# Nine of eleven tiles of the gated product: turned by the DMA crossbar instead of by TensorE

## The chip, the cores and the metric

One core of a Trainium2 chip. A core has five engines with a queue of instructions each: TensorE (matmuls and transposes, called PE in the profile, its weight loads PEld), VectorE (DVE), ScalarE (ACT), GpSimd (POOL) and SyncE (SP), which here only issues DMAs. Sixteen DMA engines move data. Engines run side by side and wait for one another through semaphores. The metric is the device time of one execution in microseconds, the median of several.

## What is computed

One layer of an encoder on 256 tokens of 2048 channels, all in float32: a gated feed-forward block, a token mixer, and a second gated feed-forward block, each between two norms and with a residual. The change touches only the two feed-forward blocks:

```
def swiglu(h, w_gate, w_up, w_down):
    return (jax.nn.silu(h @ w_gate) * (h @ w_up)) @ w_down

h = swiglu(rmsnorm(x, ffn1_pre_g[l]), ffn1_w_gate[l], ffn1_w_up[l], ffn1_w_down[l])
x = x + 0.5 * rmsnorm(h, ffn1_post_g[l])
```

The hidden width is 5632. The product `silu(..) * (..)` comes out with tokens on the partitions. The matmul with `w_down` contracts over hidden channels, so the product has to be turned first, until hidden channels lie on the partitions.

## The kernel before

Each feed-forward block (f = 0, 1; b = U1, U2) has an up stage and a down stage. The up stage makes the hidden width in 11 tiles j of 512 columns, for two groups of 128 tokens (t = 0, 1).

Every float32 weight is split into two parts: ScalarE copies `raw` into a rounded high part `whi` (`hi`, L491), VectorE subtracts it and leaves `wlo` (`lo`, L892), and TensorE makes three matmuls of each pair (`three`, L1477 to L1479). A half is a load of 512 KB, two chunks of 128 weight rows by 512 columns; a tile j has 8 halves beside 4 blocks `s`. In a block two chunks of gate and up weights are combined by sums, so that 7 products take the place of 8 (`products`, L1717, three matmuls each at L1712 to L1714). A block needs two loads by SP (L304, L306), a split of its plain parts (`block_hi`, ACT L501; `block_lo`, DVE L925), sums on VectorE (`block_t`, L908 to L911; for s = 0 of tiles 2 to 10 by GpSimd, L425 to L428), and a split of the sums (`sum_hi`, ACT L512; `sum_lo`, DVE L932). The blocks use two areas of memory in turn, A and B. A load into an area waits for products of the block before last.

The order on each engine is written out by hand. TensorE, tile j: half 0, `products` s = 0, halves 1 and 2, `products` s = 1, halves 3 and 4, `products` s = 2, half 5, `products` s = 3, half 6, the transposes `hidden(f, j-1)`, half 7. ScalarE (`up_tile`, L632) and VectorE (L1119) follow the same order somewhat ahead. After the last block of a tile ScalarE copies one result (`U`, L655) and VectorE adds the products into place in eight additions (`combine`, L1064). Then ScalarE makes `silu` into `nat` (L597), and VectorE multiplies it in place with the other half (`gated`, L1061). `products` s = 0 of the next tile waits for `gated` of the first token group (`h_ok`), as it writes into banks that `gated` reads.

`nat` is turned one tile later. `hidden` (L1666) makes eight transposes of 128 by 128 (`transpose_tile`, L1647) into the PSUM banks 4 and 5, after six additions of `combine`, which read these banks. ScalarE copies both banks into `hT` at the tile's end (`hidden_out`, L559) and raises `h_ev`; the next `silu` waits for `h_tr`, since it overwrites `nat`. The last tile, j = 10, is turned in the down stage.

Of the kernel before, what the change touches and what calls it, by code (L numbers as in the profile page):

```python
# [16 lines left out]
P = 128  # L17
SEQ, D, FF = 256, 2048, 5632
TOK = SEQ // P
KC = D // P  # L20
FC = FF // P
NT = 512
FTILES = FF // NT
# [32 lines left out]
RORDER = (6, 4, 2, 3, 0, 1, 7, 5)  # L56
HORDER = (0, 1, 4, 2, 5, 6, 3, 7, 8, 9, 10)
HPLACE = {5: 4, 8: 5, 11: 6, 14: 3, 16: 7, 19: 8, 23: 9, 27: 10}
NS = len(PAIRS)
UP = 16 + 2 * PLAIN * (FTILES - 1)  # L60
NQ = NS * (FTILES - 1)
# [59 lines left out]
def build(nc, x_d, g1pre_d, w1g_d, w1u_d, w1d_d, g1post_d, mixpre_d, win_d, lb_d, gnorm_d,  # L121
          wpool_d, psc_d, wout_d, mixpost_d, g2pre_d, w2g_d, w2u_d, w2d_d, g2post_d, out_d):
    f32 = mybir.dt.float32
    f32r = mybir.dt.float32r
    i32 = mybir.dt.int32
    ACT = mybir.ActivationFunctionType
    AX = mybir.AxisListType
# [3 lines left out]
    def at(name, kib, shape, dt=f32):  # L131
        return nc.alloc_sbuf_tensor_at(name, shape, dt, offset=base + int(kib * K))
# [5 lines left out]
    wlo2 = at("wlo2", 72, [P, 2, 1024], f32r)  # L138
    whi2 = at("whi2", 80, [P, 2, 1024], f32r)
    hT = at("hT", 64, [P, FC, SEQ])  # L140
    hT_lo = at("hT_lo", 64, [P, FC, SEQ], f32r)
    hT_hi = at("hT_hi", 108, [P, FC, SEQ], f32r)
    sraw = [at("srawA", 16, [P, 7, NT]), at("srawB", 108, [P, 7, NT])]
# [15 lines left out]
    nat = at("nat", 200, [P, TOK, NT])  # L159
# [45 lines left out]
    with ExitStack() as ctx:  # L205
        ps = [ctx.enter_context(nc.psum_tensor(f"ps{i}", [P, NT], f32)) for i in range(8)]

        def sem(name):
            return ctx.enter_context(nc.semaphore(name))
# [5 lines left out]
        p_done, p1_ok, post_ok = sem("p_done"), sem("p1_ok"), sem("post_ok")  # L215
# [3 lines left out]
        h_ev = sem("h_ev")  # L219
# [6 lines left out]
        vcol_tr, vcol_ok = sem("vcol_tr"), sem("vcol_ok")  # L226
        silu_ok, h_ok = sem("silu_ok"), sem("h_ok")
        h_tr, h_hi, h_lo = sem("h_tr"), sem("h_hi"), sem("h_lo")
        y_done, y_free, y_sq = sem("y_done"), sem("y_free"), sem("y_sq")

        ms_ok, r_ok = sem("ms_ok"), sem("r_ok")
# [253 lines left out]
        def _(act):  # L485
# [7 lines left out]
            def half_hi(b, j, h):  # L493
                hi(b + 16 + 2 * PLAIN * (j - 1) + h)
# [9 lines left out]
            def sum_hi(f, j, s):  # L504

                q = NS * (j - 1) + s
                a = area(q)
                if s == 0 and j > 1:
                    act.wait_ge(s_tp, GQ * f + j - 1)
                else:  # L510
                    act.wait_ge(s_t, vector_sums(f, j, s))
                nc.scalar.activation(flat(shi[a][:, T2:T1 + 1, :]), flat(sraw[a][:, T2:T1 + 1, :]),  # L512
                                     ACT.Copy).then_inc(s_hi, 1)
# [30 lines left out]
            def unit_hi(step, g0, u):  # L544
# [7 lines left out]
                                               ACT.Copy, scale=vcol[:, g0 + k:g0 + k + 1])  # L552
                ins.then_inc(u_hi, 1)

            def hidden_out(f, j):

                for c in range(2):
                    act.wait_ge(h_tr, 2 * (FTILES * f + j) + 1 + c)
                    nc.scalar.activation(flat(hT[:, 4 * j + 2 * c:4 * j + 2 * c + 2, :]), ps[4 + c][:],  # L559
                                         ACT.Copy).then_inc(h_ev, 1)  # L560

# [27 lines left out]
            def silu(b, j):  # L589
                f, k = (0, 0) if b == U1 else (1, 4)  # L590
                act.wait_ge(w_used, b + 16 + 2 * PLAIN * j - 1)
                if j == 0:
                    act.wait_ge(r_ok, 7 if f else 1)
                else:
                    act.wait_ge(h_tr, 2 * (FTILES * f + j))
                for t in range(TOK):
                    nc.scalar.activation(nat[:, t, :], ps[t][:], ACT.Silu,  # L597
                                         scale=rr[:, k, t:t + 1]).then_inc(silu_ok, 1)
# [33 lines left out]
            def up_tile(b, j):  # L632

                f = 0 if b == U1 else 1
                pp = (FTILES - 1) * f + j - 1
                if j == 1:
                    silu(b, 0)
                block_hi(f, j, 1)
                half_hi(b, j, 2)
                sum_hi(f, j, 1)  # L640
                half_hi(b, j, 3)
                block_hi(f, j, 2)
                half_hi(b, j, 4)
                sum_hi(f, j, 2)
                half_hi(b, j, 5)
                half_hi(b, j, 6)
                block_hi(f, j, 3)
                sum_hi(f, j, 3)
                half_hi(b, j, 7)
                hi(b + 16 + 2 * PLAIN * j)  # L650
                if j < FTILES - 1:
                    block_hi(f, j + 1, 0)
                act.wait_ge(p_done, 7 * (NQ * f + NS * j - 1) + 1)
                act.wait_ge(post_ok, 8 * pp)
                nc.scalar.activation(U[0][:], ps[4][:], ACT.Copy).then_inc(p1_ok, 1)  # L655
                hi(b + 16 + 2 * PLAIN * j + 1)
                if j < FTILES - 1:
                    sum_hi(f, j + 1, 0)
                else:
                    hidden_hi(f, 0)  # L660
                silu(b, j)
                hidden_out(f, j - 1)
                if j == FTILES - 1:
                    d = b + UP
                    hidden_hi(f, 1)
                    hi(d + 2)
                    hi(d + 3)
                    hi(d + 4)
# [125 lines left out]
            for p in range(SPLIT, 8 * INTILES):  # L794
                t, h = p // 8, p % 8
# [675 lines left out]
        def _(pe):  # L1471
# [193 lines left out]

            def hidden(f, j):  # L1666
                pe.wait_ge(h_ok, 2 * (FTILES * f + j + 1))
                if j:
                    pe.wait_ge(h_ev, 2 * (FTILES * f + j))
                transpose_tile(nat, 0, (4, 5), h_tr, True)  # L1670

# [45 lines left out]
            def products(f, j, s):  # L1717

                q = NS * (j - 1) + s
                pe.wait_ge(s_lo, 2 * (NQ * f + q) + 2)  # L1720
                if q == 0:
                    pe.wait_ge(sprep_ok, 2 * f + 2)
                if s == 0:
                    pe.wait_ge(h_ok, 2 * (FTILES * f + j - 1) + 1)
                    if j >= 2:
                        pe.wait_ge(h_ev, 2 * (FTILES * f + j - 1))
                for n in (1, 6, 2, 7, 5, 4, 3) if s == NS - 1 else (1, 2, 5, 3, 6, 7, 4):
                    product(n, q, s == 0 and n in (1, 3, 5, 6, 7)).then_inc(p_done, 1)

# [19 lines left out]
            def up(b):  # L1749
                f = 0 if b == U1 else 1  # L1750
                first_tile(b)
                for j in range(1, FTILES):
                    half(b, j, 0)
                    if j == 1:
                        half(b, j, 1)
                        products(f, j, 0)
                    else:
                        products(f, j, 0)
                        half(b, j, 1)
                    half(b, j, 2)  # L1760
                    products(f, j, 1)
                    half(b, j, 3)
                    half(b, j, 4)
                    products(f, j, 2)
                    half(b, j, 5)
                    products(f, j, 3)
                    half(b, j, 6)
                    pe.wait_ge(post_ok, 8 * ((FTILES - 1) * f + j - 1) + 6)
                    hidden(f, j - 1)
                    half(b, j, 7)  # L1770

            def second_pair(d, b):
# [83 lines left out]
            for p in range(SPLIT, 8 * INTILES):  # L1856
                t, h = p // 8, p % 8
# [126 lines left out]
```

## Time and profile before

| | us |
|---|---|
| median of 3 runs (1766.95 to 1768.15) | 1767.25 |
| the profiled execution | 1766.58 |
| its span | 1764.8 |
| TensorE busy | 1752.6 (99%) |
| VectorE busy | 1451.4 (82%) |
| ScalarE busy | 960.2 (54%) |
| GpSimd busy | 148.4 (8%) |

Busy time is the union of an engine's instructions; instructions that issue a DMA or wait are not in it. Matmuls overlap, so a single one lasts longer than the distance to the next. The chain of waits is followed back from the last instruction to what released it. The two up stages lie at about 0 to 475 us and 1060 to 1525 us.

### The profile page before, as it was taken

The numbers are of one execution on the slowest core, as the hardware profiler recorded it, in microseconds if no ns is written. First come the engines' busy times: TensorE is split into PE (matmuls) and PEld (weight loads), VectorE is DVE, ScalarE is ACT, GpSimd is POOL, SyncE is SP. The second block draws the span as 40 slices with busy tenths as digits, with TensorE's granted clock in tenths as the row PEclk, the third lists the DMA queues.
The fourth block names the chain that finished last, engine by engine and source line by source line (L and its number), as shares of the span: only waits on it lengthen the run. The fifth ranks groups of instructions, "written<-read, shape, count | busy, mean of one in ns | idle before, by whom it ended". The sixth has DMA issues, their size and how long they took to land.

```text
span 1764.8 us, 20124 instructions
## 1 busy us (share of the span) xinstructions
PE 1752.6 (99%) x8012; PEld 1454.9 (82%) x8012; DVE 1451.4 (82%) x1439; ACT 960.2 (54%) x1027; POOL 148.4 (8%) x185
## 2 busy tenths in 40 slices
PE   9999999999999999999999999999999999999998
PEld 7888888888888888888888887888888888888886
DVE  6999999999887767755856558999999999987666
ACT  5655555555555445744444447555555555564543
POOL 0011111111000000260001000111111111000000
PEclk9999999999999999999999999999999999999999
DMA  8566666666566655765554655666666666565664
GB/s 287 185 204 201 200 200 203 201 206 202 179 211 197 205 196 194 223 184 167 162 149 139 213 175 189 203 198 200 205 208 194 201 205 206 186 199 191 206 203 154
DMA packets 155774, 345.36 MB, mean 196 GB/s; under 512 B 10569, under 2 KB 11153, under 8 KB 155297
## 3 DMA queue, kind: packets, MB, share of 16 engines
q1 hardware_dynamic: 154832, 339.79, 61.8%
q0 software_dynamic: 736, 4.26, 0.7%
q8 instruction: 63, 1.03, 0.2%
q14 instruction: 31, 0.25, 0.0%
q10 hardware_dynamic: 112, 0.03, 0.0%
HBM read 341.94 MB, written 2.10 MB: 195 GB/s over the span
## 4 chain that ended last, share of the span: by engine, by line
PE 96%; DMA 1%; DVE 1%; ACT 1%; issue 0%; SPq 0%; DVEq 0%; POOLq 0%; POOL 0%
PE ps L1477 22%; PE ps L1479 22%; PE ps L1478 22%; PE ps L1712 7%; PE ps L1713 7%; PE ps L1714 7%; PE ps L1786 2%; PE ps L1788 2%; PE ps L1789 2%; PE ps L1647 1%; PE ps L1890 1%; DMA raw<-in_ffn_w_down_dram 0%; DMA raw<-in_ffn_w_gate_dram 0%; PE ps L1573 0%; PE ps L1496 0%
## 5 line engine op out<-in xcount | busy, mean ns | idle before, releaser
L892 DVE TENSOR_TENSOR wlo<-raw,whi 128x1024 fp32r<-128x1024 f32 x440 | 541.3, 1249 | 159.6 <-ACT whi L491 158.3
L491 ACT ACTIVATE whi<-raw 128x1024 fp32r<-128x1024 f32 x440 | 456.2, 1056 | 270.2 <-DMA raw<-in_ffn_w_down_dram 152.4
L1477 PE MATMUL ps<-whi,xT_hi 128*128 128x512 f32 x1080 | 426.2, 395 | 0.7 <-DVE wlo L892 0.5
L1479 PE MATMUL ps<-whi,xT_lo 128*128 128x512 f32 x1080 | 421.0, 390 | 0.0
L1478 PE MATMUL ps<-wlo,xT_hi 128*128 128x512 f32 x1080 | 420.5, 389 | 0.0
L1477 PE MATMUL ps<-whi,hT_hi 128*128 128x512 f32 x672 | 261.9, 390 | 0.0
L1479 PE MATMUL ps<-whi,hT_lo 128*128 128x512 f32 x672 | 261.5, 389 | 0.0
L1478 PE MATMUL ps<-wlo,hT_hi 128*128 128x512 f32 x672 | 261.4, 389 | 0.0
L1477 PEld LDWEIGHTS ps<-whi,xT_hi 128*128 128x128 f32 x1080 | 202.8, 188 | 44.0 <-DVE wlo L892 1.3
L1479 PEld LDWEIGHTS ps<-whi,xT_lo 128*128 128x128 f32 x1080 | 202.7, 188 | 42.7
L1478 PEld LDWEIGHTS ps<-wlo,xT_hi 128*128 128x128 f32 x1080 | 203.0, 188 | 40.2
L1479 PEld LDWEIGHTS ps<-whi,hT_lo 128*128 128x128 f32 x672 | 126.2, 188 | 26.3
L1477 PEld LDWEIGHTS ps<-whi,hT_hi 128*128 128x128 f32 x672 | 126.2, 188 | 26.2
L1478 PEld LDWEIGHTS ps<-wlo,hT_hi 128*128 128x128 f32 x672 | 126.2, 188 | 25.8
L512 ACT ACTIVATE shiA<-srawA 128x2048 fp32r<-128x2048 f32 x40 | 76.9, 1922 | 98.6 <-DVE srawA L911 98.6
L512 ACT ACTIVATE shiB<-srawB 128x2048 fp32r<-128x2048 f32 x40 | 76.8, 1920 | 78.5 <-POOL srawB L428 52.1
L501 ACT ACTIVATE shiB<-srawB 128x1536 fp32r<-128x1536 f32 x40 | 59.6, 1490 | 91.3 <-DMA srawB<-in_ffn_w_up_dram 91.3
L932 DVE TENSOR_TENSOR sloA<-srawA,shiA 128x2048 fp32r<-128x2048 f32 x40 | 91.5, 2288 | 3.9 <-ACT shiA L512 3.9
L932 DVE TENSOR_TENSOR sloB<-srawB,shiB 128x2048 fp32r<-128x2048 f32 x40 | 91.3, 2282 | 0.0
L501 ACT ACTIVATE shiA<-srawA 128x1536 fp32r<-128x1536 f32 x40 | 59.9, 1498 | 46.8 <-DMA srawA<-in_ffn_w_up_dram 46.8
L1072 DVE TENSOR_TENSOR U<-ps,U 128x512 f32<-128x512 f32 x80 | 53.2, 684 | 34.7 <-ACT U L655 30.2
L425 POOL TENSOR_TENSOR srawB<-srawB 128x512 f32<-128x512 f32 x18 | 23.3, 1293 | 656.8 <-ACT U L655 656.8
(214 smaller groups left out, 2523.6 us busy)
## 6 DMA issues: line engine op xcount, KB each, us to landing
raw<-in_ffn_w_down_dram SPq DMA_DIRECT2D x136, 512.0 KB, 3.8
raw<-in_ffn_w_gate_dram SPq DMA_DIRECT2D x96, 512.0 KB, 3.7
raw<-in_ffn_w_up_dram SPq DMA_DIRECT2D x96, 512.0 KB, 3.7
raw<-in_w_in_dram SPq DMA_DIRECT2D x80, 512.0 KB, 3.7
srawB<-in_ffn_w_gate_dram SPq DMA_DIRECT2D x40, 512.0 KB, 4.8
srawB<-in_ffn_w_up_dram SPq DMA_DIRECT2D x40, 512.0 KB, 4.9
srawA<-in_ffn_w_gate_dram SPq DMA_DIRECT2D x40, 512.0 KB, 4.5
srawA<-in_ffn_w_up_dram SPq DMA_DIRECT2D x40, 512.0 KB, 4.6
```

The lines of the kernel that those rows point to most:

```text
L491: nc.scalar.activation(hi_of(g), raw_of(g), ACT.Copy).then_inc(hi_ready, 1)
L501: nc.scalar.activation(flat(shi[a][:, B22:B21 + 1, :]), flat(sraw[a][:, B22:B21 + 1, :]), ACT.Copy).then_inc(s_hi, 1)
L512: nc.scalar.activation(flat(shi[a][:, T2:T1 + 1, :]), flat(sraw[a][:, T2:T1 + 1, :]), ACT.Copy).then_inc(s_hi, 1)
L892: V.tensor_tensor(lo_of(g), raw_of(g), hi_of(g).bitcast(f32), ALU.subtract).then_inc(lo_ready, 1)
L932: V.tensor_tensor(flat(slo[a][:, T2:T1 + 1, :]), flat(sraw[a][:, T2:T1 + 1, :]), flat(shi[a][:, T2:T1 + 1, :]).bitcast(f32), ALU.subtract) ...
L1072: V.tensor_tensor(out[:], a[:], b[:], ALU.add).then_inc(post_ok, 1)
L1477: mm(bank, a_hi, w_hi, start=start, stop=False, skip_group_check=skip)
L1478: mm(bank, a_hi, w_lo, start=False, stop=False, skip_group_check=skip)
L1479: return mm(bank, a_lo, w_hi, start=False, stop=stop, skip_group_check=skip)
L1712: mm(ps[bank][:], l_hi, shi[a][:, col, :], start=start, stop=False, skip_group_check=True)
L1713: mm(ps[bank][:], l_hi, slo[a][:, col, :], start=False, stop=False, skip_group_check=True)
L1714: return mm(ps[bank][:], l_lo, shi[a][:, col, :], start=False, stop=q % NS == NS - 1, skip_group_check=True)
```

## The change

Tiles 0 to 8 (`XBAR = FTILES - 2` of them) of each up stage are no longer turned by TensorE. In tile j + 1, ScalarE copies `nat` of tile j, one token group at a time, as 16-bit numbers from interleaved halves into two planes (`h_parts`), waits for its own copy, and issues a DMA from its own queue that transposes 128 by 1024 16-bit elements into `h_turned`. This stands ahead of its splits of halves 5 and 6. At the tile's end, `hidden_out` joins the halves into `hT` by two strided 16-bit copies. Waits on TensorE, on `h_ev` and ahead of `hidden`, go for these tiles, as does ScalarE's wait on `h_tr` ahead of `silu`. Tiles 9 and 10 go as before.

```diff
--- before.py
+++ after.py
@@ -56,6 +56,7 @@
 RORDER = (6, 4, 2, 3, 0, 1, 7, 5)
 HORDER = (0, 1, 4, 2, 5, 6, 3, 7, 8, 9, 10)
 HPLACE = {5: 4, 8: 5, 11: 6, 14: 3, 16: 7, 19: 8, 23: 9, 27: 10}
+XBAR = FTILES - 2
 NS = len(PAIRS)
 UP = 16 + 2 * PLAIN * (FTILES - 1)
 NQ = NS * (FTILES - 1)
@@ -122,6 +123,7 @@
           wpool_d, psc_d, wout_d, mixpost_d, g2pre_d, w2g_d, w2u_d, w2d_d, g2post_d, out_d):
     f32 = mybir.dt.float32
     f32r = mybir.dt.float32r
+    u16 = mybir.dt.uint16
     i32 = mybir.dt.int32
     ACT = mybir.ActivationFunctionType
     AX = mybir.AxisListType
@@ -138,6 +140,8 @@
     wlo2 = at("wlo2", 72, [P, 2, 1024], f32r)
     whi2 = at("whi2", 80, [P, 2, 1024], f32r)
     hT = at("hT", 64, [P, FC, SEQ])
+    h_parts = at("h_parts", 104, [P, TOK, 2 * NT], u16)
+    h_turned = at("h_turned", 100, [P, 8, SEQ], u16)
     hT_lo = at("hT_lo", 64, [P, FC, SEQ], f32r)
     hT_hi = at("hT_hi", 108, [P, FC, SEQ], f32r)
     sraw = [at("srawA", 16, [P, 7, NT]), at("srawB", 108, [P, 7, NT])]
@@ -226,6 +230,7 @@
         vcol_tr, vcol_ok = sem("vcol_tr"), sem("vcol_ok")
         silu_ok, h_ok = sem("silu_ok"), sem("h_ok")
         h_tr, h_hi, h_lo = sem("h_tr"), sem("h_hi"), sem("h_lo")
+        h_parted, h_turn = sem("h_parted"), sem("h_turn")
         y_done, y_free, y_sq = sem("y_done"), sem("y_free"), sem("y_sq")
 
         ms_ok, r_ok = sem("ms_ok"), sem("r_ok")
@@ -552,10 +557,33 @@
                                                ACT.Copy, scale=vcol[:, g0 + k:g0 + k + 1])
                 ins.then_inc(u_hi, 1)
 
+            def hidden_parts(f, j, t):
+
+                n = XBAR * f + j
+                act.wait_ge(h_ok, 2 * (FTILES * f + j) + t + 1)
+                if n:
+                    act.wait_ge(h_turn, 32 * n)
+                nc.scalar.activation(h_parts[:, t, :].rearrange("p (two n) -> p two n", two=2),
+                                     nat[:, t, :].bitcast(u16).rearrange("p (n two) -> p two n", two=2),
+                                     ACT.Copy).then_inc(h_parted, 1)
+                act.wait_ge(h_parted, 2 * n + t + 1)
+                if n:
+                    act.wait_ge(h_ev, 2 * (FTILES * f + j))
+                act.dma_start(h_turned[:, :, t * P:(t + 1) * P], h_parts[:, t, :], transpose=True).then_inc(h_turn, 16)
+
             def hidden_out(f, j):
 
+                if j < XBAR:
+                    act.wait_ge(h_turn, 32 * (XBAR * f + j + 1))
+                    for c in range(2):
+                        nc.scalar.activation(
+                            hT[:, 4 * j + 2 * c:4 * j + 2 * c + 2, :].bitcast(u16).rearrange(
+                                "p k (n two) -> p two k n", two=2),
+                            h_turned[:].rearrange("p (two k) n -> p two k n", two=2)[:, :, 2 * c:2 * c + 2, :],
+                            ACT.Copy).then_inc(h_ev, 1)
+                    return
                 for c in range(2):
-                    act.wait_ge(h_tr, 2 * (FTILES * f + j) + 1 + c)
+                    act.wait_ge(h_tr, 2 * (2 * f + j - XBAR) + 1 + c)
                     nc.scalar.activation(flat(hT[:, 4 * j + 2 * c:4 * j + 2 * c + 2, :]), ps[4 + c][:],
                                          ACT.Copy).then_inc(h_ev, 1)
 
@@ -591,8 +619,8 @@
                 act.wait_ge(w_used, b + 16 + 2 * PLAIN * j - 1)
                 if j == 0:
                     act.wait_ge(r_ok, 7 if f else 1)
-                else:
-                    act.wait_ge(h_tr, 2 * (FTILES * f + j))
+                elif j > XBAR:
+                    act.wait_ge(h_tr, 2 * (2 * f + j - XBAR))
                 for t in range(TOK):
                     nc.scalar.activation(nat[:, t, :], ps[t][:], ACT.Silu,
                                          scale=rr[:, k, t:t + 1]).then_inc(silu_ok, 1)
@@ -642,7 +670,11 @@
                 block_hi(f, j, 2)
                 half_hi(b, j, 4)
                 sum_hi(f, j, 2)
+                if j <= XBAR:
+                    hidden_parts(f, j - 1, 0)
                 half_hi(b, j, 5)
+                if j <= XBAR:
+                    hidden_parts(f, j - 1, 1)
                 half_hi(b, j, 6)
                 block_hi(f, j, 3)
                 sum_hi(f, j, 3)
@@ -1665,7 +1697,7 @@
 
             def hidden(f, j):
                 pe.wait_ge(h_ok, 2 * (FTILES * f + j + 1))
-                if j:
+                if j > XBAR:
                     pe.wait_ge(h_ev, 2 * (FTILES * f + j))
                 transpose_tile(nat, 0, (4, 5), h_tr, True)
 
@@ -1722,8 +1754,6 @@
                     pe.wait_ge(sprep_ok, 2 * f + 2)
                 if s == 0:
                     pe.wait_ge(h_ok, 2 * (FTILES * f + j - 1) + 1)
-                    if j >= 2:
-                        pe.wait_ge(h_ev, 2 * (FTILES * f + j - 1))
                 for n in (1, 6, 2, 7, 5, 4, 3) if s == NS - 1 else (1, 2, 5, 3, 6, 7, 4):
                     product(n, q, s == 0 and n in (1, 3, 5, 6, 7)).then_inc(p_done, 1)
 
@@ -1765,8 +1795,9 @@
                     half(b, j, 5)
                     products(f, j, 3)
                     half(b, j, 6)
-                    pe.wait_ge(post_ok, 8 * ((FTILES - 1) * f + j - 1) + 6)
-                    hidden(f, j - 1)
+                    if j > XBAR:
+                        pe.wait_ge(post_ok, 8 * ((FTILES - 1) * f + j - 1) + 6)
+                        hidden(f, j - 1)
                     half(b, j, 7)
 
             def second_pair(d, b):
```

## Rows read from the trace of the kernel before

**Rows 1.** The page: its head, TensorE's busy time, the chain by engine.
```profile
span 1764.8 us, 20124 instructions
...
PE 1752.6 (99%) x8012; PEld 1454.9 (82%) x8012; DVE 1451.4 (82%) x1439; ACT 960.2 (54%) x1027; POOL 148.4 (8%) x185
...
PE 96%; DMA 1%; DVE 1%; ACT 1%; issue 0%; SPq 0%; DVEq 0%; POOLq 0%; POOL 0%
```

**Rows 2.** Busy us of each engine in one tile, clock, DMA share, GB/s.
```profile
263.80:305.40 41.60, 41.60 (x189) 34.53 (x188) 39.21 (x36) 23.76 (x22) 5.19 (x4) 1.00 0.68 201
```

**Rows 3.** Timeline of TensorE: start, us, engine, line, operation; end of half 6, transposes, half 7.
```profile
301.68 0.39 PE L1479 MATMUL ps<-whi,xT_lo 128*128 128x512 f32 x1
301.91 1.03 PE L1647 MATMUL ps<-ident,nat 128*128 128x128 f32 x8
302.70 0.48 PE L1477 MATMUL ps<-whi,xT_hi 128*128 128x512 f32 x1
303.02 0.40 PE L1478 MATMUL ps<-wlo,xT_hi 128*128 128x512 f32 x1
```

**Rows 4.** Groups by line and shape: count, busy us and mean ns, idle before.
```profile
L1647 PE MATMUL ps<-ident,nat 128*128 128x128 f32 x176 | 22.8, 272 | 0.0
L491 ACT ACTIVATE whi<-raw 128x1024 fp32r<-128x1024 f32 x440 | 456.2, 1056 | 270.2 <-DMA raw<-in_ffn_w_down_dram 152.4 <-DMA raw<-in_w_in_dram 41.2 <-DMA raw<-in_w_out_dram 39.3
L559 ACT ACTIVATE hT<-ps 128x512 f32<-128x512 f32 x44 | 23.8, 601 | 0.0
```

**Rows 5.** Timeline of DMA issues on the queues of ScalarE and SP: start, us held.
```profile
0.81 0.42 ACTq L786 DMA_DIRECT2D vrest<-in_mix_pre_g_dram  x1
...
15.14 1.23 SPq L306 DMA_DIRECT2D srawB<-in_ffn_w_up_dram  x1
...
279.66 0.37 SPq L306 DMA_DIRECT2D srawA<-in_ffn_w_up_dram  x1
...
289.86 0.37 SPq L306 DMA_DIRECT2D srawB<-in_ffn_w_up_dram  x1
```

**Rows 6.** Timeline of ScalarE, VectorE and TensorE around the tile's last block.
```profile
280.11 1.99 ACT L491 ACTIVATE whi<-raw 128x1024 fp32r<-128x1024 f32 x2
...
284.43 1.22 DVE L892 TENSOR_TENSOR wlo<-raw,whi 128x1024 fp32r<-128x1024 f32 x1
...
290.23 2.29 DVE L932 TENSOR_TENSOR sloA<-srawA,shiA 128x2048 fp32r<-128x2048 f32 x1 [0.20 <-ACT shiA L512]
...
294.43 0.39 PE L1712 MATMUL ps<-shiA,xT_hi 128*128 128x512 f32 x1
294.67 1.49 ACT L501 ACTIVATE shiB<-srawB 128x1536 fp32r<-128x1536 f32 x1 [2.58 <-DMA srawB<-in_ffn_w_up_dram]
296.06 0.58 ACT L655 ACTIVATE U<-ps 128x512 f32<-128x512 f32 x1
296.67 0.69 DVE L1072 TENSOR_TENSOR U<-ps,U 128x512 f32<-128x512 f32 x1 [1.89 <-ACT U L655]
...
300.27 1.29 DVE L1072 TENSOR_TENSOR ps<-ps,U 128x512 f32<-128x512 f32 x2
```

**Rows 7.** Timeline, three of 18 pairs: `gated`, and the next tile's first matmul of `products`.
```profile
98.19 1.40 DVE L1061 SCALAR_TENSOR_TENSOR nat<-ps,rr,nat 128x512 f32<-128x512 f32 x2
99.63 0.39 PE L1712 MATMUL ps<-shiB,xT_hi 128*128 128x512 f32 x1
...
1399.31 1.39 DVE L1061 SCALAR_TENSOR_TENSOR nat<-ps,rr,nat 128x512 f32<-128x512 f32 x2
1400.14 0.47 PE L1712 MATMUL ps<-shiB,xT_hi 128*128 128x512 f32 x1
...
1482.67 1.40 DVE L1061 SCALAR_TENSOR_TENSOR nat<-ps,rr,nat 128x512 f32<-128x512 f32 x2
1483.70 0.40 PE L1712 MATMUL ps<-shiB,xT_hi 128*128 128x512 f32 x1
```

**Rows 8.** The page, DMA queues: packets, MB, share of 16 engines.
```profile
q1 hardware_dynamic: 154832, 339.79, 61.8%
```

## The prediction, made before the changed kernel ran

> **What bounds the kernel now.** I read the page's busy shares first, then its chain of waits, then the stretch of one column tile, then the hand-overs inside that tile. TensorE is busy 99% of the span and is 96% of the chain that ended last [rows 1], so time taken from TensorE shortens the kernel, as long as nothing else is nearly as late. One column tile of an up stage lasts 41.60 us, in which TensorE never rests, VectorE works 39.21 us, ScalarE 23.76 us, and the 16 DMA engines are 68% busy, with the granted clock at 1.00, its level of 2.4 GHz [rows 2]. So VectorE has only 2.4 us of air in a tile. The question is whether the removed TensorE work is worth more than what ScalarE, VectorE and the DMA engines may now be late with.
>
> The execution profiled took 1766.58 us, 1.8 us more than its span; the median of the runs is 1767.25 us. I add my sum to the former and then 0.7 us.
>
> **Removed from TensorE.** Of 176 transposes of `nat` at L1647 [rows 4], 8 for each of nine tiles in two stages go: 144. Their single duration (272 ns) overstates them, since they overlap. In the timeline the last matmul of half 6 starts at 301.68, eight transposes at 301.91, and half 7 then goes on at 302.70 and 303.02 [rows 3]. Matmuls follow each other every 0.227 us, so without transposes the one at 303.02 would start at 302.13. A tile loses 0.88 us or so; 18 tiles give 15.9 us. That is the ceiling. The wait in front of them (six adds of `combine`) goes too, but half 7 still waits for the seventh and eighth add, which end by 301.56 [rows 6]; half 7 would start at 301.91. That costs nothing.
>
> **What is late next.** The next step after half 7 and half 0 is `products` of the next tile, which waits for the first half of `gated`. In the tile shown VectorE runs without a gap from 296.67, when `combine` starts [rows 6], to there. `combine` waits for the copy of U at 296.06, that waits on ScalarE behind the `block_hi` of 294.67, and that for the weights whose second load SP issued at 289.86 [rows 5, 6]; that load is released by the third of the tile's four `products`, long before the transposes. So this chain doesn't move when they go. How close is it? In the 18 tiles the first matmul of `products` starts between 0.83 and 1.44 us after `gated` does, 1.15 us on average (20.74 us in all); the first, the shortest and the last pair are shown [rows 7]. The shortest one is a real wait, so about 0.87 us is the least that the pair can have. The slack is 0.28 us a tile, 5 us in 18. Of 15.9 us removed, 11 turn at once into a wait of TensorE on VectorE. The gain that can be had is 5.1 us, unless VectorE gets work off its hands earlier, and nothing in the change does that.
>
> **Added to ScalarE, in front of halves 5 and 6.** For each token half, `hidden_parts` copies 1024 16-bit elements a partition, waits for its own copy, and issues one transposing DMA. Behind it in ScalarE's queue stand the splits of halves 5 and 6, which VectorE wants, and behind those the sums of the last block, which TensorE wants. No row has a 16-bit copy; the row of 1024 32-bit elements takes 1.06 us (1.00 to 1.06 when back to back) [rows 4, 6], half of it would be the other end, and I take 0.95 as a step in a queue, since it counts elements. The own wait is between 0.03 us (296.64 to 296.67, one engine to another [rows 6]) and 0.13 us (the shortest pair, 0.83, less half of the 1.39 that `gated` takes [rows 7]); I take 0.13, since the copy has to leave ScalarE first.
>
> The issue is the dear unknown. A plain issue holds its queue 0.37 us on SP and 0.42 us on ScalarE; with earlier descriptors still queued one held SP 1.23 us [rows 5]. The transfer writes 8 runs of 256 B to each of 128 partitions, 1024 runs, where a weight load has 256 runs of 2 KB and takes 0.37: by runs that is 1.48 us (an estimate from that row). Lower end 0.37, upper end 1.48. I take 1.48: the backed-up row shows that an issue does stretch with what is queued, 1024 small pieces queue up, and 1.23 lies near that end.
>
> Sum: before, ScalarE ends half 6 at 282.10 and VectorE takes it at 284.43 [rows 6], 2.33 us of cover. Two insertions delay it by 2 x (0.95 + 0.13 + 1.48) = 5.12 us, so VectorE comes 2.79 us late. From there VectorE has no gap up to the last split of the block, 290.23 + 2.29 = 292.52, and TensorE needs that for the matmul at 294.43 [rows 6]: 1.9 us, less 0.3 for the hand-over and the weight load. TensorE waits 2.79 - 1.6 = 1.2 us there in each tile. At an issue of 0.37 VectorE is 0.6 us late and TensorE doesn't notice; the break-even with the 0.28 us gained lies at an issue of 1.0 us. A wait there isn't given back later: the copy of U then comes from TensorE itself. Per tile 1.2 - 0.28 = 0.92 us, in 18 tiles +16.6 us.
>
> **Added at the tile's end.** Two joins of 1024 elements (1.06 us) replace two copies of 0.60 us [rows 4]: +0.9 us of ScalarE after `silu`, where it next waits for VectorE's sums; hidden. The wait for the transfer stands there as well, some 20 us after the issue, so a transfer may take long without being seen. The removed waits on `h_ev` and `h_tr` cost nothing before.
>
> **Added to the DMA engines.** Queue 1 spent 61.8% of 16 x 1764.8 us on 154,832 packets [rows 8], 0.113 us each at 2.2 KB. A 256 B piece costs between 0.013 (by bytes) and 0.113 us (by packets), so a transfer, 64 pieces an engine, takes 0.84 to 7.2 us, and a tile gets 1.7 to 14.4 us on top of 28.3 (68% of 41.6 [rows 2]). I take the lower third, where they fit between loads; the upper end is a rival.
>
> 1766.6 + 16.6 + 0.7 gives 1784 us.
>
> **Rivals.** *Cheap issue.* If the issue is like a plain one (0.37 us) and the transfer short, ScalarE's insertions stay covered (above) and only the gain is left: 1767.25 - 5 = 1762 us, or up to 1767 if half of the slack is lost. For it speaks that 16 runs on ScalarE cost 0.42 and 256 on SP 0.37 [rows 5]: no growth with runs there. The Trainium skill speaks for it too (Advanced Engine Details and Errata, "X-Bar Transpose (TRN2)": transposing DMAs are as fast as regular ones); no row here shows one, and by that rule the time would be 1762 us.
>
> *DMA engines fill up.* At 7.2 us a transfer 28.3 + 14.4 = 42.7 us of DMA work meet a tile of 41.6 us. Loads of the last block, issued at 279.66 [rows 5] when the first transfer starts, share the engines with it and land up to 3 us later, on the chain above. It decides from about 4 us a transfer. Cost 1.1 to 3.5 us a tile, 20 to 63 us: 1787 to 1830, middle 1810. Against it: SP's loads keep their own queue, and 32% of the engines' time is free. The Trainium skill speaks for it (VectorE: DVE Perf Modes, "The three transpose paths": a 128 by 128 block of 16 bits takes 1309 ns on the crossbar, 390 ns on TensorE); one transfer has 8 such blocks, so by that page it would take 10.5 us and this rival would come true.
>
> *Issue far dearer.* If ScalarE pays per piece, 2 us and more: each further 1 us adds 2 us a tile, 36 us in all: at 2.5 us 1820, at 4 us 1875. Nothing in the trace bounds this from above but the rows used.
>
> **How the numbers follow.** Forecast, issue of 1.0 to 1.6 us: 0.45, range 1768 to 1790, time 1784. Cheap issue: 0.23. DMA engines full: 0.18. Far dearer issue: 0.14. A measurement of this kernel tells some 0.2% (3.5 us) from no change. Of the cheap case 0.12 is faster by more than that (only nearly the whole 5 us counts), 0.11 the same; of the forecast's low end 0.06 is the same. Faster 0.12, same 0.17, slower 0.71. The range takes in the cheap case and most of the DMA case and leaves out the dearest issues: 1761 to 1830.
>
> **What would show it.** TensorE's transposes at L1647 fall from 176 to 32. Right: the wait list has TensorE waiting for VectorE's split of the sums (L932) in the last block of a tile, and ScalarE's queue holds a transposing issue of 1 to 1.6 us. Right for the next-late step: `products` after `gated` at 0.83 to 0.9 us in every undisturbed tile. Wrong: issues near 0.4 us and no wait at L932 (cheap); `block_hi` or half splits waiting longer on DMA (engines full); a tile of 43.5 us or more with ScalarE's queue the cause (dearer). It would also be wrong if tiles shrank by the whole 0.88 us: then the chain into `products` isn't fixed, as I say it is.

## The result, and the profile after

| | before | after |
|---|---|---|
| median of 5 runs, us | 1767.93 | 1776.79 |
| ratio, 95% interval | 1 | 1.0052 (1.0041 to 1.0063) |
| span of the profiled execution, us | 1764.8 | 1774.3 |

The change made the kernel slower by half a per cent, 8.9 us. The forecast was 1784 us, 16.6 us slower.

The page of the changed kernel: head, busy time, DMA queues, and the chain by engine, which answer to [rows 1] and [rows 8].

```profile
span 1774.3 us, 19940 instructions
...
PE 1747.0 (98%) x7868; PEld 1437.2 (81%) x7868; DVE 1449.9 (82%) x1439; ACT 1022.0 (58%) x1063; POOL 152.3 (9%) x185
...
q1 hardware_dynamic: 154832, 339.79, 61.2%
q10 hardware_dynamic: 38128, 9.47, 3.8%
...
PE 63%; DVE 20%; issue 9%; ACT 5%; ACTq 2%; DMA 1%; SPq 0%; DVEq 0%; POOLq 0%; POOL 0%
```

TensorE was 96% of the chain before and is 63% now; VectorE, ScalarE and ScalarE's queue came in. Queue 10 carries the transposing DMAs. Their 38,016 packets (112 were there before) took 3.8% of 16 engines for 1774.3 us: 1.87 us of each engine for each of 36 transfers.

The timeline of the changed kernel around the last block of the tile that answers to [rows 6], and the first matmul of the next tile's `products` [rows 7]:

```profile
286.00 1.04 ACT L566 ACTIVATE h_parts<-nat 128x1024 uint16<-128x1024 uint16 x1
...
287.07 1.25 ACTq L572 DMA_TRANSPOSE h_turned<-h_parts  x1
...
288.37 1.06 ACT L496 ACTIVATE whi<-raw 128x1024 fp32r<-128x1024 f32 x1 [1.33 <-issue]
...
289.33 1.04 ACT L566 ACTIVATE h_parts<-nat 128x1024 uint16<-128x1024 uint16 x1
289.46 1.23 DVE L924 TENSOR_TENSOR wlo<-raw,whi 128x1024 fp32r<-128x1024 f32 x1 [0.19 <-ACT whi L496]
...
290.40 1.25 ACTq L572 DMA_TRANSPOSE h_turned<-h_parts  x1
...
291.70 1.06 ACT L496 ACTIVATE whi<-raw 128x1024 fp32r<-128x1024 f32 x1 [1.32 <-issue]
...
292.79 1.23 DVE L924 TENSOR_TENSOR wlo<-raw,whi 128x1024 fp32r<-128x1024 f32 x1 [2.10 <-ACT whi L496]
...
298.59 2.29 DVE L964 TENSOR_TENSOR sloA<-srawA,shiA 128x2048 fp32r<-128x2048 f32 x1 [0.19 <-ACT shiA L517]
...
300.94 0.50 PE L1744 MATMUL ps<-shiA,xT_hi 128*128 128x512 f32 x1 [0.58 <-DVE sloA L964]
...
313.31 1.40 DVE L1093 SCALAR_TENSOR_TENSOR nat<-ps,rr,nat 128x512 f32<-128x512 f32 x2
...
314.19 0.47 PE L1744 MATMUL ps<-shiB,xT_hi 128*128 128x512 f32 x1
```

One insertion holds ScalarE from 286.00 to 288.37, 2.37 us, more than half of it the issue of the DMA. VectorE waits 0.19 and 2.10 us for the splits of halves 5 and 6, and TensorE waits 0.58 us for the split sums. The pair of `gated` and `products` is 0.88 us apart, as in all 18 tiles (0.88 or 0.89 us; 0.83 to 1.44 before [rows 7]), so TensorE takes up `gated` as early as it can in each. Over all tiles the list of waits has (us in total, times, longest):

```profile
PE ps L1744 <- DVE sloA L964: 13.8, 18, 2.3
```

These are 18 waits against none before: 2.31 and 1.86 us in the two tiles j = 1, and 0.58 to 0.63 us, 0.60 on average, in the 16 others, which I call the steady ones. Where the 9.5 us of span lie is read from the copies of U, one in each tile j = 1 to 10 of a stage (count, ns, first and last start). Before, and after, in either stage:

```profile
L655 ACT ACTIVATE U<-ps x10: 575/579/598, 87.2 to 462.1; 128x512 f32<-128x512 f32 x10
L655 ACT ACTIVATE U<-ps x10: 576/578/598, 1137.3 to 1512.5; 128x512 f32<-128x512 f32 x10
```
```profile
L687 ACT ACTIVATE U<-ps x10: 577/598/603, 91.1 to 469.1; 128x512 f32<-128x512 f32 x10
L687 ACT ACTIVATE U<-ps x10: 577/594/601, 1145.4 to 1522.2; 128x512 f32<-128x512 f32 x10
```

Nine steps from tile to tile took 374.9 and 375.2 us before, 378.0 and 376.8 after: 4.7 us more in 18 steps, 0.26 us each. 1.2 us of it lie in one tile, where the load ahead of the copy of U took 6.5 us from its issue to the split that waits for it, against 4.7 to 5.3 in the other steady tiles. The way to the first copy of U grew by 3.9 us in the first stage and by 1.1 us (676.3 against 675.2, from the last copy of the first stage) in the second. So half of the loss lies about the two tiles j = 1 (0.6 us of it is older: from 8 us on, behind the first loads, TensorE ran that much later). There the same insertions made TensorE wait longer, here in the first stage:

```profile
88.90 0.50 PE L1744 MATMUL ps<-shiA,xT_hi 128*128 128x512 f32 x1 [2.31 <-DVE sloA L964]
```

The trace of the kernel before has a likely reason. In this tile VectorE's last split of the block ended at 85.02 and TensorE's first matmul of it started at 85.79:

```profile
82.73 2.29 DVE L932 TENSOR_TENSOR sloA<-srawA,shiA 128x2048 fp32r<-128x2048 f32 x1 [0.19 <-ACT shiA L512]
...
85.79 0.39 PE L1712 MATMUL ps<-shiA,xT_hi 128*128 128x512 f32 x1
```

That is a cushion of 0.77 us. It was 0.09 us in the tile j = 1 of the second stage, and 1.7 to 2.2 us in the other 18 last blocks; the 1.9 us of [rows 6] is one of these. No run was made to test it, but e3 below, whose insertions are shorter, agrees: it waits for the split sums only twice, 0.44 and 0.54 us, in these two tiles.

### The profile page after: what moved, and what is told of

It is laid out like the page before. It is cut to its first block, busy times and chain, and to the rows that moved or that the text cites. A ratio compares the mean times of both kernels' runs of the same rounds, so it can differ in the third digit from the quotient of the medians.

```text
span 1774.3 us, 19940 instructions
## 1 busy us (share of the span) xinstructions
PE 1747.0 (98%) x7868; PEld 1437.2 (81%) x7868; DVE 1449.9 (82%) x1439; ACT 1022.0 (58%) x1063; POOL 152.3 (9%) x185
## 4 chain that ended last, share of the span: by engine, by line
PE 63%; DVE 20%; issue 9%; ACT 5%; ACTq 2%; DMA 1%; SPq 0%; DVEq 0%; POOLq 0%; POOL 0%
PE ps L1509 15%; PE ps L1511 15%; PE ps L1510 15%; DVE wlo L924 4%; PE ps L1744 3%; PE ps L1746 3%; PE ps L1745 3%; ACTq L572 2%; DVE sloA L964 2%; DVE srawA L940 2%; ACT h_parts L566 2%; ACT shiA L517 2%; PE ps L1817 2%; PE ps L1819 2%; PE ps L1820 2%
## 5 line engine op out<-in xcount | busy, mean ns | idle before, releaser
L430 POOL TENSOR_TENSOR srawB<-srawB 128x512 f32<-128x512 f32 x18 | 27.1, 1506 | 663.6 <-ACT U L687 663.6
L1744 PE MATMUL ps<-shiA,xT_hi 128*128 128x512 f32 x160 | 64.3, 402 | 13.8 <-DVE sloA L964 13.8
L957 DVE TENSOR_TENSOR sloA<-srawA,shiA 128x1536 fp32r<-128x1536 f32 x40 | 70.3, 1758 | 1.4
```

Of the source, the lines that this page charges most:

```text
L957: V.tensor_tensor(flat(slo[a][:, B22:B21 + 1, :]), flat(w[:, B22:B21 + 1, :]), flat(shi[a][:, B22:B21 + 1, :]).bitcast(f32), ALU.subtract) ...
L1744: mm(ps[bank][:], l_hi, shi[a][:, col, :], start=start, stop=False, skip_group_check=True)
```

## The experiments

All were timed in five rounds against the kernel before, whose median was 1766.80 us beside e1 to e4, 1767.04 beside e5 to e8 and 1766.54 beside e9 to e11.

| | us | ratio to before (95%) |
|---|---|---|
| e1 no turning | 1764.16 | 0.9983 (0.9974 to 0.9991) |
| e2 no turning, U first | 1749.75 | 0.9905 (0.9891 to 0.9918) |
| e3 plain DMAs | 1764.38 | 0.9986 (0.9977 to 0.9995) |
| e4 insertions spread | 1767.46 | 1.0004 (0.9995 to 1.0013) |
| e5 issued by SP | 1765.10 | 0.9989 (0.9980 to 0.9998) |
| e6 spread, U first | 1750.20 | 0.9905 (0.9892 to 0.9919) |
| e7 after, U first | 1774.97 | 1.0047 (1.0034 to 1.0060) |
| e8 before, U first | 1766.46 | 0.9996 (0.9987 to 1.0005) |
| e9 after, transposes back | 1780.07 | 1.0075 (1.0061 to 1.0089) |
| e10 copies doubled | 1829.10 | 1.0352 (1.0338 to 1.0365) |
| e11 issued by SP, U first | 1749.77 | 0.9904 (0.9891 to 0.9917) |

**e1 and e2: what the removal is worth.** Both leave the turning of tiles 0 to 8 out.

```diff
-                if j <= XBAR:
-                    hidden_parts(f, j - 1, 0)
...
-                    act.wait_ge(h_turn, 32 * (XBAR * f + j + 1))
                     for c in range(2):
-                        nc.scalar.activation(
-                            hT[:, 4 * j + 2 * c:4 * j + 2 * c + 2, :].bitcast(u16).rearrange(
-                                "p k (n two) -> p two k n", two=2),
-                            h_turned[:].rearrange("p (two k) n -> p two k n", two=2)[:, :, 2 * c:2 * c + 2, :],
-                            ACT.Copy).then_inc(h_ev, 1)
+                        nc.scalar.activation(flat(hT[:, 4 * j + 2 * c:4 * j + 2 * c + 2, :]),
+                                             flat(xT_hi[:, 2 * c:2 * c + 2, :].bitcast(f32)), ACT.Copy).then_inc(h_ev, 1)
```

> Leaves out the turning of tiles 0 to 8 altogether: no transposes on TensorE, no 16-bit copies, no transposing DMAs; hT gets a copy of other data, by two copies of 512 elements as before. Theory (the chain from the copy of U over combine to gated fixes when products of the next tile may start, and lets only 0.28 us a tile go): 5 us under the kernel before, 1763 (1760 to 1765). Rival (TensorE is the only bound, a free ScalarE would give all of the 0.88 us a tile): 1752.

e2 has this as well, in ScalarE's `up_tile`:

```diff
-                if j < FTILES - 1:
-                    block_hi(f, j + 1, 0)
                 act.wait_ge(p_done, 7 * (NQ * f + NS * j - 1) + 1)
                 act.wait_ge(post_ok, 8 * pp)
                 nc.scalar.activation(U[0][:], ps[4][:], ACT.Copy).then_inc(p1_ok, 1)
+                if j < FTILES - 1:
+                    block_hi(f, j + 1, 0)
```

> As e1 (the turning left out), but ScalarE copies U ahead of block_hi of the next tile, not behind it. Theory: U was held 0.6 us by that split, so the chain to products moves 0.6 us earlier, its slack is 0.28 + 0.6 = 0.9 us a tile, and the whole 0.88 us is gained: 1752 to 1755. Rival (the chain is set by VectorE's own work or by products itself): as e1, 1763.

e1 gained 3.0 us (1.6 to 4.6), e2 16.8 us, all that the transposes cost TensorE and 2 us more than expected. So with nothing at all added the removal is worth 3 us, since the chain from U to `products` was nearly as late. The waits that TensorE met in e1, matmuls and weight loads (us in total, times, longest), and the copies of U in e2:

```profile
PE ps L1501 <- ACT nat L621: 3.8, 11, 0.7
...
PEld ps L1501 <- issue: 10.8, 19, 1.1
PEld ps L1736 <- issue: 8.8, 18, 0.5
```
```profile
L677 ACT ACTIVATE U<-ps x10: 598/598/600, 87.2 to 454.5; 128x512 f32<-128x512 f32 x10
L677 ACT ACTIVATE U<-ps x10: 598/598/599, 1128.0 to 1495.6; 128x512 f32<-128x512 f32 x10
```

L1736 is `products`, as forecast. L1501 waiting for `nat` L621 is half 0 waiting for `silu`, which hangs on U too: GpSimd's sums start at U, `sum_hi` waits for them and `silu` stands behind it. I hadn't listed that wait, and it takes part of the 5 us. In e2 a step is 40.81 us (367.3 / 9): eight halves of 12 and four `products` of 21 matmuls at 0.227 us are 40.9. TensorE is the only bound again.

**e8: the order of U alone.** The same edit of `up_tile` in the kernel before.

> The kernel before, with TensorE's transposes, and only the copy of U moved ahead. Theory (TensorE never waited on that chain there, but for some tenths in three of 18 tiles): 1766 (1765 to 1768). Rival (the order of U alone is worth the 14 us between e1 and e2): 1753.

No difference that can be told. The order of U pays only where TensorE has less to do.

**e3 and e5: is it the issue, or the transfer?** e3 replaces the transposing DMA by a plain one, e5 issues the transposing one from SP.

```diff
-                act.dma_start(h_turned[:, :, t * P:(t + 1) * P], h_parts[:, t, :], transpose=True).then_inc(h_turn, 16)
+                act.dma_start(h_turned[:, :, t * P:(t + 1) * P], h_parts[:, t, :].rearrange("p (k n) -> p k n", k=8)).then_inc(h_turn, 16)
```

> The changed kernel with the 36 DMAs not transposing: same source, same destination, same 1024 runs of 256 B, same queue and place (hT then holds data that is not turned). Theory (the issue that holds ScalarE's queue for 1.25 us is the transposing one's own, and it alone makes TensorE wait): issue near 0.4 us, VectorE 0.4 us late at half 6, no wait of TensorE: 1763 (1761 to 1766). Rival of my prediction's reason (an issue grows with its runs): issue stays near 1.25 us, time 1777. Rival (traffic of the transfer, or the 16-bit copies): time near 1775.

```diff
+                def turn(f, j):
+                    n = XBAR * f + j
+                    for t in range(TOK):
+                        sp.wait_ge(h_parted, 2 * n + t + 1)
+                        if n:
+                            sp.wait_ge(h_ev, 2 * (FTILES * f + j))
+                        sp.dma_start(h_turned[:, :, t * P:(t + 1) * P], h_parts[:, t, :],
+                                     transpose=True).then_inc(h_turn, 16)
...
                     half(j, 6)
                     sums(j, 3)
+                    if j <= XBAR:
+                        turn(f, j - 1)
...
-                act.dma_start(h_turned[:, :, t * P:(t + 1) * P], h_parts[:, t, :], transpose=True).then_inc(h_turn, 16)
```

> The changed kernel with the same transposing DMAs issued by SP (behind its loads of the tile's last block, ahead of half 7) in place of ScalarE; the 16-bit copies stay where they are. Theory (the issue that holds ScalarE's queue makes TensorE wait; the transfer itself costs next to nothing there): no wait on the split sums of the last block, 1764 (1762 to 1767), as with the plain DMAs. Rival (the crossbar's transfers slow the loads of the last block): 1773 to 1777.

Both came out where e1 is. The issues of e3 and of e5 (ns least, median, most):

```profile
L572 ACTq DMA_DIRECT2D h_turned<-h_parts x36: 601/602/678, 74.0 to 1455.5; - x36
```
```profile
L305 SPq DMA_TRANSPOSE h_turned<-h_parts x36: 1231/1250/2187, 74.2 to 1456.8; - x36
```

The plain DMA of the same pieces holds the queue 0.60 us, not the 0.4 that I expected, the transposing one 1.25 us on either queue. On SP that hold costs nothing that can be told from e1, with the same transfers at about the same time. So the hold on ScalarE's queue makes the changed kernel slow, not the transfers.

**e4, e6 and e11: other places.** e4 moves the insertions to where ScalarE had stood idle:

```diff
                 sum_hi(f, j, 2)
-                if j <= XBAR:
-                    hidden_parts(f, j - 1, 0)
                 half_hi(b, j, 5)
-                if j <= XBAR:
-                    hidden_parts(f, j - 1, 1)
                 half_hi(b, j, 6)
+                if j <= XBAR:
+                    hidden_parts(f, j - 1, 0)
                 block_hi(f, j, 3)
...
                 hi(b + 16 + 2 * PLAIN * j)
+                if j <= XBAR:
+                    hidden_parts(f, j - 1, 1)
```

> The changed kernel with the two insertions of ScalarE moved: the first behind the split of half 6 (a gap of 2.62 us before), the second behind the split of the next tile's half 0 (a gap of 2.58 us before). Each takes 0.95 + 0.03 + 1.25 + 0.05 = 2.3 us. Theory (the place in ScalarE's queue costs, nothing else of the new path): no wait of TensorE on the split sums of the last block, 1763 (1761 to 1766), faster than both kernels. Rival (ScalarE's added work or the DMA traffic costs wherever it stands): 1773 to 1777.

The wait on the split sums went, but e4 came out with the kernel before, not 4 us under it. The second insertion now stands ahead of `block_hi` and U, and its transfer beside the load that `block_hi` waits for. Two tiles of e4:

```profile
127.55 1.26 ACTq L572 DMA_TRANSPOSE h_turned<-h_parts  x1
128.85 1.49 ACT L506 ACTIVATE shiB<-srawB 128x1536 fp32r<-128x1536 f32 x1 [1.33 <-DMA srawB<-in_ffn_w_up_dram]
...
253.19 1.25 ACTq L572 DMA_TRANSPOSE h_turned<-h_parts  x1
255.72 1.49 ACT L506 ACTIVATE shiB<-srawB 128x1536 fp32r<-128x1536 f32 x1 [2.56 <-DMA srawB<-in_ffn_w_up_dram]
```

In the first, ScalarE goes on when its issue is over; in the second it waits 1.3 us longer for the load. From the issue of that load to `block_hi` it is 4.85 us on average before (4.54 to 5.11 in 18 tiles) and 5.25 us in e4 (4.63 to 6.22). The chain to `products` starts there. e6 takes U off this path: it is e4 with U first. It frees the chain of the late load and of the insertion at once, and so doesn't tell the two apart.

> The spread insertions and the copy of U ahead of block_hi of the next tile. Theory (in the spread kernel half the tiles got their last load 1 us later, beside a transfer, and passed it on through block_hi, U, combine and gated to products; with U first that chain no longer hangs on the load): tiles of 40.8 to 41.1 us, 1750 to 1755. Rival (the transfers cost through other loads as well, or GpSimd's sums take over as the latest): 1758 to 1764.

e11 is e5 with U first.

> The DMAs issued by SP (as e5) and the copy of U first. Theory (with the issue off ScalarE's queue the ring of VectorE and ScalarE has no forced wait, and with U first the chain to products is 0.6 us earlier): TensorE is the bound again, 1750 (1749 to 1753), like e6. Rival (transfers beside the loads of the last block still cost): 1755 to 1762.

Both turn all nine tiles and run at 1750 us, 0.95% under the kernel before, as fast as e2, which leaves the turning out. Here the crossbar's turning is hidden whole. The wait list of e6 for TensorE is down to one row, at the kernel's start:

```profile
PE ps L1881 <- DMA vrow<-in_ffn_pre_g_dram: 2.6, 1, 2.6
```

**e7 and e9: what bounds the changed kernel.** e7 is the changed kernel with U first.

> The changed kernel with only the copy of U moved ahead. Theory (two waits in series: 0.77 us a tile on the split sums of the last block, which stays, and the one at products and half 0, which goes): e2 plus 13.8 us, 1764 (1761 to 1767). Rival (one chain, so that freeing its end frees all): 1750 to 1754. Rival (the wait on the split sums sets all): 1775.

My theory of two waits in series gave 1764 us; it fell. U first is worth nothing there that can be told (1775.0 against 1776.8 us, and the intervals overlap). Busy us in one tile of e7 (PE, PEld, DVE, ACT, POOL; clock, DMA share, GB/s), and VectorE's waits in it:

```profile
251.39:293.39 42.00, 41.39 (x182) 33.62 (x181) 39.20 (x36) 27.30 (x23) 5.51 (x4) 1.00 0.74 216
```
```profile
288.07 1.23 DVE L924 TENSOR_TENSOR wlo<-raw,whi 128x1024 fp32r<-128x1024 f32 x1 [0.20 <-ACT whi L496]
...
291.39 1.22 DVE L924 TENSOR_TENSOR wlo<-raw,whi 128x1024 fp32r<-128x1024 f32 x1 [2.10 <-ACT whi L496]
...
297.19 2.29 DVE L964 TENSOR_TENSOR sloA<-srawA,shiA 128x2048 fp32r<-128x2048 f32 x1 [0.19 <-ACT shiA L517]
```

VectorE works 39.20 us, as before [rows 2], and stands 2.49 us in these three waits, 41.7 of 42.0 us. Everywhere else it goes from one instruction to the next; the 1.89 us that it waited for U before [rows 6] is gone. A new ring closes: VectorE's sums of the third block release ScalarE's `sum_hi`, the two insertions and the splits of halves 5 and 6 follow, VectorE waits for these, and works without a break up to the same sums one tile on. No load is in the ring. Of TensorE's work only the 21 matmuls of the last block come near it: they end just as VectorE gets to the additions that read them, and the profile's chain runs through them (257.53 to 262.66), but VectorE's additions keep their step of 0.60 us there. If so, TensorE's other work should hardly count. e9 puts eight transposes a tile back on TensorE (of `x`, results unused):

```diff
                     half(b, j, 6)
-                    if j > XBAR:
-                        pe.wait_ge(post_ok, 8 * ((FTILES - 1) * f + j - 1) + 6)
+                    pe.wait_ge(post_ok, 8 * ((FTILES - 1) * f + j - 1) + 6)
+                    if j > XBAR:
                         hidden(f, j - 1)
+                    else:
+                        for n in range(8):
+                            nc.tensor.transpose(ps[4 + n // 4][:, P * (n % 4):P * (n % 4 + 1)],
+                                                x[:, n % 2, P * n:P * (n + 1)], ident[:])
```

> The changed kernel with eight transposes put back on TensorE in the old place for each of the 18 tiles (of other data, their results unused), behind the old wait on combine. Theory, formed after e7 (in the changed kernel a tile is a ring of VectorE and ScalarE alone: VectorE's 39.2 us of work and 2.5 us that it waits for ScalarE at halves 5 and 6; TensorE has 0.6 us or more to spare in each tile): no change from the changed kernel, 1777 (1775 to 1780). Rival (TensorE's work still counts, as the wait on the split sums comes on top of it): 16 us more, 1793.

3.3 us more than the changed kernel, where 16 us of work went in, and the two intervals just meet. The theory holds in the main. TensorE's 41.7 us, as in the kernel before, and the ring's 42.0 lie close, which may be why a small part shows; that wasn't tried.

**e10: the dose.** Each 16-bit copy done twice.

```diff
-                nc.scalar.activation(h_parts[:, t, :].rearrange("p (two n) -> p two n", two=2),
-                                     nat[:, t, :].bitcast(u16).rearrange("p (n two) -> p two n", two=2),
-                                     ACT.Copy).then_inc(h_parted, 1)
-                act.wait_ge(h_parted, 2 * n + t + 1)
+                for r in range(2):
+                    nc.scalar.activation(h_parts[:, t, :].rearrange("p (two n) -> p two n", two=2),
+                                         nat[:, t, :].bitcast(u16).rearrange("p (n two) -> p two n", two=2),
+                                         ACT.Copy).then_inc(h_parted, 1)
+                    act.wait_ge(h_parted, 2 * (2 * n + t) + r + 1)
```

> The changed kernel with each 16-bit copy done twice, one after the other, so that each of the 36 insertions holds ScalarE 1.07 us longer; nothing else. Theory (VectorE's wait on ScalarE goes into the ring one for one): 2.1 us a tile, 18 tiles, 38.5 us over the changed kernel, 1815 (1810 to 1818). Rival (part of ScalarE's queue ahead of half 5 is covered by VectorE's own splits): 20 us over it, 1797. Rival (the transfers, not the queue, cost): 1777.

52.3 us over the changed kernel, where 38.5 was expected. Two steps of e10 from one copy of U to the next show the excess (columns as above; the clock is the last but two):

```profile
92.62:138.45 45.83, 43.31 (x181) 35.28 (x180) 38.58 (x36) 29.38 (x26) 5.15 (x4) 0.95 0.69 195
409.62:453.80 44.18, 41.41 (x181) 33.63 (x180) 39.21 (x36) 29.28 (x25) 5.51 (x4) 1.00 0.69 202
```

The second ran at full clock throughout. Five steps with the insertions did, 43.8 to 44.8 us, 44.3 on average: 2.3 us over the 42.0 of e7, where 2.1 us of copies went in. So the ring takes the dose one for one, as I expected. Five others had about 5 us at half the clock, and took 45.7 to 46.0 us. I had priced only the ring. Stretch and row of e10's first wait of TensorE, and of e7's in the same place:

```profile
90.70:95.00 4.30, 4.22 (x10) 3.36 (x11) 2.98 (x4) 2.92 (x3) 1.58 (x2) 0.50 0.22 82
```
```profile
90.78 0.79 PE L1745 MATMUL ps<-shiA,xT_hi 128*128 128x512 f32 x1 [4.30 <-DVE sloA L965]
91.37 0.63 PE L1746 MATMUL ps<-sloA,xT_hi 128*128 128x512 f32 x1
91.79 0.63 PE L1747 MATMUL ps<-shiA,xT_lo 128*128 128x512 f32 x1
```
```profile
90.20:93.00 2.80, 2.80 (x8) 2.23 (x7) 1.81 (x4) 2.19 (x2) 2.71 (x2) 0.50 0.17 14
```
```profile
88.48 0.50 PE L1744 MATMUL ps<-shiA,xT_hi 128*128 128x512 f32 x1 [2.18 <-DVE sloA L964]
```

In e10 TensorE stood 4.30 us; then its granted clock was 0.50, the level of 1.2 GHz, and matmuls followed each other every 0.43 us in place of 0.23, until about 97 us. The length of the wait doesn't settle it. In e7 and e9 waits of 2.18 and 2.40 us in the same place were followed by 3.4 us at 0.50, in the changed kernel one of 2.31 us by a clock of 1.00. Of e10's 18 waits (2.5 to 4.3 us) ten had such a stretch beside them and eight, up to 3.42 us long, had none.

## Why the prediction came out as it did

**The direction, and where TensorE waits: right.** TensorE's gain was to be taken by the chain from U to `products`, and ScalarE's insertions were to make VectorE late at half 6 and TensorE wait for the split sums of the last block. All three are in the profile after; e1 shows the first by itself, e3 and e5 the other two. What bounds a steady tile was wrong.

**The size: 16.6 us forecast, 8.9 measured.** Four terms of the sum were off. The range, 1761 to 1830 us, also took in the cheap case and most of the DMA case, so it says little for the sum that the result lies in it.

- *The issue.* Taken as 1.48 us by counting runs of 256 B; measured 1.25 us. The reason was only partly right: a plain DMA of these runs holds 0.60 us (e3), against 0.37 for a load; the rest belongs to transposing. With the own wait at 0.03 us, an insertion is 2.37 us, not 2.56, VectorE is 2.29 us late, not 2.79, and TensorE waits 0.60 us in a steady tile, not 1.2.
- *The cushion.* 1.9 us, read in one tile, was put at all 18. The tiles j = 1 had 0.77 and 0.09 us, and there TensorE waited 2.31 and 1.86 us.
- *The gain.* 5.1 us forecast, 3.0 in e1: the wait of half 0 on `silu` wasn't counted.
- *"Per tile 1.2 - 0.28".* I added a loss and a gain as if both lay on TensorE's path. With the mean of all 18 waits this subtraction would give 0.77 - 0.28 = 0.49 us a tile, 8.8 us, and so seem right to the tenth. That is luck: the mean mixes 0.60 us in 16 tiles with the two long waits. In a steady tile it gives 0.32 us, near the 0.26 lost, but e7 shows that the tile isn't made so: with U first e2 gained the whole 0.88 us a tile, and e7 gained nothing. e7, e9 and e10 show that in the changed kernel a steady tile is VectorE's 39.2 us and its forced waits. I had read that VectorE had only 2.4 us of air, and that number is what decides: 2.5 us of new waits use it up.

**"A wait there isn't given back later":** wrong in the steady tiles. Of 0.60 us of new waiting 0.26 us remained, as the gain and VectorE's earlier waits for U went into it.

**The rivals.** The cheap issue is what e3 and e5 are: 1764 and 1765 us, where 1762 was forecast. The Trainium skill (Advanced Engine Details and Errata, "X-Bar Transpose (TRN2)") says that transposing DMAs are as fast as regular ones. The traces agree on the time from issue to landing, 4.8 us in the changed kernel and 4.9 for the plain DMA of e3. They don't agree on the time of the DMA engines, 1.87 us of each against 1.2 for a plain transfer (queue 10 of e3, below), nor on the issue, 1.25 against 0.60 us, and the issue is what counts here. Full DMA engines didn't come: 1.87 us a transfer lies near the lower of my bounds (0.84 to 7.2). By the table of the Trainium skill (VectorE: DVE Perf Modes, "The three transpose paths", 1309 ns a block) eight blocks in turn would take 10.5 us, an estimate; the measured transfer, 4.8 us to its landing, is far shorter. Much dearer issues didn't come. Queue 10 of e3 (packets, MB, share of 16 engines):

```profile
q10 hardware_dynamic: 37552, 9.47, 2.4%
```

**Hidden edits.** The joins took 1.36 us each, not 1.06, and stayed hidden.

## What to carry to other kernels

- When work is taken off the bounding engine, look for the chain that arrives just behind it, and price the gain by that slack: 0.88 us a tile was worth 0.17, until one copy was moved ahead of a split that waits for a load (e1 to e2).
- A DMA isn't free for the engine that issues it: count how long the issue holds the queue, and which split or copy stands behind it. Moved to SP's queue (e5), or, once U's copy goes first, to places with a gap (e6), the same 36 issues cost nothing that can be told.
- A cushion read in one tile isn't the cushion of all: 1.9 us there, 0.77 and 0.09 us in the first tiles of the two stages that have the insertions.
- An engine that is busy 94% of a tile has to be counted with its forced waits: work plus waits is the next tile time, and gains elsewhere don't lower it.

## What the runs showed of the hardware that I had not expected

- A transposing DMA of 128 by 1024 16-bit elements between places in SBUF holds its queue 1.25 us, on ScalarE's and on SP's alike, and up to 2.2 us in e5 and 3.2 in e11; a plain one of the same pieces 0.60 us; a 512 KB load 0.37 us. Of each DMA engine a transposing transfer took 1.87 us, a plain one 1.2.
- ScalarE's 16-bit copy took 1.04 us for 1024 elements when it read with a stride and 1.36 us when it wrote with one. The two rows, of the changed kernel:

```profile
L566 ACT ACTIVATE h_parts<-nat 128x1024 uint16<-128x1024 uint16 x36 | 37.4, 1040 | 0.0
...
L579 ACT ACTIVATE hT<-h_turned 128x1024 uint16<-128x1024 uint16 x36 | 46.5, 1362 | 0.0
```

- In e10 a wait of 4.30 us of TensorE was followed by a stretch at half the clock, in e7 one of 2.18 us, so a wait there cost more than itself; in the changed kernel's profile one of 2.31 us was not.
